# A feed-forward in two phases, with seven half products in place of eight in the product up

## The chip, the cores and the metric

The kernel runs on one core of a Trainium2 chip. The metric is the device time of one execution in microseconds (us). TensorE (PE) multiplies matrices, with its sequencer's weight loads (PEld) beside it; VectorE (DVE), ScalarE (ACT) and GpSimd (POOL) work element by element; SyncE (SP) issues nearly all DMAs. Each engine takes its instructions strictly in the order in which the kernel writes them, and waits on semaphores.

## What is computed

Two layers of a transformer trunk over 1152 tokens (128 context tokens, then 1024 latent ones) of width 1024. Each layer is a mixer (attention and pooling in layer 0, convolution and Fourier mixing in layer 1), an output product, a LayerNorm, and then the gated feed-forward that this change is about:

```python
def conv_ffn(u, w_up, cw, cb, w_down):
    a, g = jnp.split(u @ w_up, 2, axis=-1)
    return (jax.nn.silu(depthwise_conv(a, cw, cb)) * g) @ w_down
...
        u = layer_norm(x) * (1 + sc2) + sh2
        f = conv_ffn(u, w_up[l], ffn_conv_w[l], ffn_conv_b[l], w_down[l])
        x = layer_norm(DEEPNORM_ALPHA * x + g2 * f, ln_g[l, 1], ln_b[l, 1])
```

w_up is 1024 x 5632 and w_down 2816 x 1024, in fp32. The convolution has width 3 over the tokens, context and latent apart.

## The kernel before

Every product is made of three passes: each operand is split into a rounded upper part (an ACT copy, line L905, "hi") and the rest (a DVE subtraction, L1434, "lo"), and hi by hi, hi by lo and lo by hi are added up in PSUM. The 1152 tokens are 9 tiles of 128, or 3 chunks of 384. PSUM has 8 banks of 512 fp32 columns.

The feed-forward of a layer goes over the 2816 channels in 22 blocks of 128, two blocks to a group, 11 groups (`Ffn` on each engine, `ffn` and `ffn_group` on PE). **Up**: for each block, `up_chunk` makes the a rows and the gate rows for three chunks: 2 x 3 x 24 = 144 matmuls of 384 columns (8 pieces of the 1024 channels by 3 passes), by `chunk`, L2106. ACT copies a out of PSUM, DVE does the convolution (L1708 to L1710), ACT the SiLU (L1264), DVE multiplies by the gate rows in PSUM (L1777), and ACT and DVE split h into `hh`. **Down**: after two blocks, `down_half` (L2321) multiplies the h of the group by its 256 rows of w_down, tile by tile and half by half: 18 x 6 = 108 matmuls of 512 columns in PSUM banks 6 and 7 in turn. DVE adds each result to `acc` in SBUF (L1747), 18 additions a group. w_down has been multiplied by the gate row g2 in advance (L1731, L1733), once for context and once for latent tokens.

Before it stands the middle of the layer (`ln_mid` on PE, `ln_act` on ACT, `ln_vec` on DVE, `ln_affine` on POOL): output product tile by tile (L2073), then per tile the residual (DVE L1499, L1502), LayerNorm 1 (DVE statistics, ACT L985, POOL L862 and L864 for gain and shift), LayerNorm 2 (ACT L1004 into `ln_z`), `ln_turn` on PE (8 transposes, L2018), and modulation on ACT (8 instructions, L976), then a hi copy and a lo subtraction into `act_b`. PE starts on the first block of the feed-forward in between: chunk 0 needs tiles 0 to 2, chunk 1 tiles 3 to 5, chunk 2 tiles 6 to 8.

After it, in layer 0, each tile of `acc` goes through two more LayerNorms, a transpose and a modulation while PE does the last group's down and the last blocks of the conditioning product (`end_turn`, `end_block`), then layer 1's input products (`four_chunk`). In layer 1 the last LayerNorm of each tile follows the last down, and its rows are stored.

The order is written out by hand on each engine. Semaphores that matter here: `act_rdy` (tiles split), `h_mul` (h made), `z_rdy` and `mod_done` (LayerNorm 2 and modulation).

## Time and profile before

| | |
|---|---|
| median of 3 runs | 2805.47 us (2804.4 to 2806.04) |
| the profiled execution's span | 2803.4 us |
| PE busy | 2667.1 us, 95% |
| DVE busy | 1510.2 us, 54% |
| ACT busy | 920.3 us, 33% |
| DMA, mean | 70 GB/s |
| up matmuls (L2106, both layers and the input products) | 807.5 + 610.2 us |
| down matmuls (L2321, latent rows) | 501.4 us |

The profiled execution spans 2803.4 us, 2.07 us less than the median of the runs; the sum below is made against the span. A busy PE is not PE at its peak: its records overlap, so the pace is read from the distance between starts. "PEclk" is the clock that TensorE was granted, 1.00 for 2.4 GHz and 0.50 for 1.2 GHz.

### The profile page before, as it was taken

What the parts mean: (1) busy time and instruction counts of PE and PEld (TensorE: products, weight loads), DVE (VectorE), ACT (ScalarE), POOL (GpSimd) and SP (SyncE); (2) the same over time, 40 slices, a digit from 0 to 9 for tenths busy, and PEclk for the clock granted to TensorE, in tenths of its full rate; (3) what the DMA queues carried; (4) which work ended last, traced back from release to release, by engine and by line L of the source; (5) the groups of instructions that cost most, each with busy time, mean ns of one, the idle gap of its engine ahead of it and who ended that gap; (6) DMA issues with size and microseconds to landing.
All of it is one profiled execution on the core that took longest, in us unless ns stands there. A gap on an engine that the chain in (4) does not pass through costs nothing.

```text
span 2803.4 us, 36152 instructions
## 1 busy us (share of the span) xinstructions
PE 2667.1 (95%) x13884; PEld 2380.4 (85%) x13884; DVE 1510.2 (54%) x2157; ACT 920.3 (33%) x1402; POOL 422.0 (15%) x236
## 2 busy tenths in 40 slices
PE   5799899998999999999997999999999999999997
PEld 2487688687999999999995999978899999999995
DVE  2236677656555555555557433356555555555557
ACT  4412677645221222222226411136222222222213
POOL 1060587433000000000007000024000000000003
PEclk7889999999999999999999999999999999999999
DMA  9911100213111111111116212132311111111112
GB/s 330 336 38 36 31 1 1 69 69 136 45 45 37 45 45 39 43 45 45 45 34 257 63 46 67 53 105 87 109 45 45 45 45 45 45 37 40 35 31 83
DMA packets 170992, 196.09 MB, mean 70 GB/s; under 512 B 7098, under 2 KB 125350, under 8 KB 170912
## 3 DMA queue, kind: packets, MB, share of 16 engines
q1 hardware_dynamic: 169844, 194.43, 21.2%
q8 instruction: 53, 0.87, 0.1%
q10 hardware_dynamic: 491, 0.42, 0.1%
q14 instruction: 28, 0.22, 0.0%
q0 software_dynamic: 576, 0.15, 0.0%
HBM read 175.64 MB, written 19.33 MB: 70 GB/s over the span
## 4 chain that ended last, share of the span: by engine, by line
PE 83%; DVE 6%; ACT 4%; issue 3%; DMA 2%; POOL 1%; SPq 0%; ACTq 0%; POOLq 0%; DVEq 0%
PE ps L2106 48%; PE ps L2321 18%; PE ps L2073 5%; DVE small L1634 2%; DMA ada_w<-in_w_ada 2%; PE ps L2056 1%; PE ps L2154 1%; ACT p_exp L1144 1%; PE ps L2212 1%; PE ps L2233 1%; DVE stats L1464 1%; ACT ps L1305 1%; PE ps L2234 1%; PE ps L2018 1%; PE ps L2255 1%
## 5 line engine op out<-in xcount | busy, mean ns | idle before, releaser
L2106 PE MATMUL ps<-act_b,uw 128*128 128x384 f32 x4608 | 807.5, 338 | 8.9 <-DVE act_b L1434 7.4
L2106 PEld LDWEIGHTS ps<-act_b,uw 128*128 128x128 f32 x4608 | 803.6, 189 | 10.7 <-DVE act_b L1434 8.0
L2106 PEld LDWEIGHTS ps<-act_a,uw 128*128 128x128 f32 x3456 | 605.3, 190 | 14.2 <-issue 5.9
L2106 PE MATMUL ps<-act_a,uw 128*128 128x384 f32 x3456 | 610.2, 339 | 6.8 <-DVE act_a L1434 5.3
L2321 PE MATMUL ps<-dw,hh 128*128 128x512 f32 x2112 | 501.4, 397 | 9.1 <-DVE acc L1747 9.1
L2321 PEld LDWEIGHTS ps<-dw,hh 128*128 128x128 f32 x2112 | 397.2, 189 | 111.6 <-DVE acc L1747 9.9
L1747 DVE TENSOR_TENSOR acc<-acc,ps 128x512 f32<-128x512 f32 x360 | 245.8, 686 | 216.7 <-PE ps L2321 216.7
L905 ACT ACTIVATE fa<-ps 128x384 f32<-128x384 f32 (+2 forms) x176 | 67.3, 410 | 839.2 <-PE ps L2106 839.2
L1708 DVE TENSOR_SCALAR ft<-fa,fgrp 128x1153 f32<-128x1153 f32 x44 | 38.7, 880 | 299.0 <-ACT fa L905 284.1
L1434 DVE TENSOR_TENSOR uw<-raw_u,uw 128x1024 fp32r<-128x1024 f32 x112 | 136.6, 1221 | 86.3 <-ACT uw L905 83.0
L849 POOL TENSOR_TENSOR p_low<-p_exp,p_top 128x1536 fp32r<-128x1536 f32 (+1 forms) x50 | 170.9, 3420 | 71.2 <-ACT p_top L905 70.2
L1777 DVE TENSOR_TENSOR fh<-ft,ps 128x384 f32<-128x384 f32 (+2 forms) x176 | 73.9, 450 | 168.4 <-PE ps L2106 160.8
L888 POOL TENSOR_TENSOR acc<-acc,gb_end 128x1024 f32<-128x1024 f32 x9 | 21.3, 2376 | 821.8 <-ACT acc L1285 821.8
L905 ACT ACTIVATE uw<-raw_u 128x1024 fp32r<-128x1024 f32 x112 | 117.8, 1054 | 68.5 <-PE ps L2106 66.2
L905 ACT ACTIVATE hh<-fh 128x384 fp32r<-128x384 f32 x132 | 66.5, 520 | 205.6 <-DVE fh L1777 205.6
L881 POOL TENSOR_SCALAR acc<-acc,stats 128x1024 f32<-128x1024 f32 x9 | 10.8, 1199 | 806.6 <-DVE stats L1472 806.6
L862 POOL TENSOR_TENSOR ln_y<-ln_y,gbm 128x1024 f32<-128x1024 f32 x18 | 43.5, 2417 | 422.9 <-ACT ln_y L985 422.9
L1634 DVE TENSOR_REDUCE small<-ps 128x1 f32<-128x1152 f32 (+1 forms) x72 | 88.7, 1232 | 25.0 <-PE ps L2212 24.3
L1264 ACT ACTIVATE ft<-ft 128x1153 f32<-128x1153 f32 x44 | 51.5, 1171 | 132.7 <-DVE ft L1710 126.8
L1144 ACT ACTIVATE p_exp<-ps 128x1536 f32<-128x1536 f32 (+1 forms) x50 | 71.0, 1421 | 39.4 <-PE ps L2234 39.3
L1639 DVE RECIPROCAL o_inv<-o_raw 64x128 f32<-64x128 f32 x72 | 67.1, 939 | 29.7 <-ACT o_raw L905 28.9
L1434 DVE TENSOR_TENSOR hh<-fh,hh 128x384 fp32r<-128x384 f32 x132 | 73.2, 555 | 17.4 <-ACT hh L905 12.0
(215 smaller groups left out, 3094.2 us busy)
## 6 DMA issues: line engine op xcount, KB each, us to landing
raw_u<-in_w_up SPq DMA_DIRECT2D x88, 512.0 KB, 4.0
ada_w<-in_w_ada SPq DMA_DIRECT2D x52, 512.0 KB, 6.5
raw_d<-in_w_down SPq DMA_DIRECT2D x44, 512.0 KB, 3.7
end_w<-in_w_ada SPq DMA_DIRECT2D x24, 512.0 KB, 7.3
late_w<-in_w_ada SPq DMA_DIRECT2D x20, 512.0 KB, 7.0
raw_u<-in_w_in_odd SPq DMA_DIRECT2D x20, 512.0 KB, 3.9
ln_y<-in_x_all SPq DMA_DIRECT2D x18, 512.0 KB, 4.6
xs<-ln_y SPq DMA_DIRECT2D x18, 512.0 KB, 2.6
```

What stands on the lines that cost most here:

```text
L849: gp.tensor_tensor(p_low[:, s % 3, 0:nb, :], p_exp[:, s % 2, 0:nb, :], p_top[:, s % 3, 0:nb, :].bitcast(F32), ALU.subtract).then_inc(p_lo, 1)
L905: return act.activation(o, i, ACT.Copy)
L1144: act.activation(p_exp[:, s % 2, 0:nb, :], ps[:, 3:3 + nb, :], ACT.Exp).then_inc(exp_done, 1)
L1264: act.activation(ft[:, 1:PADW - 2], ft[:, 1:PADW - 2], ACT.Silu).then_inc(silu_done, 1)
L1434: return v.tensor_tensor(dst, src, hi.bitcast(F32), ALU.subtract)
L1634: v.tensor_reduce(g.peak(h), ps[:, 0:nb, 0:nw], mybir.AxisListType.XY, ALU.max, negate=True).then_inc(mx_done, 1)
L1639: v.reciprocal(o_inv[g.out, cols_], o_raw[g.sum, cols_]).then_inc(inv_done, 1)
L1747: return v.tensor_tensor(a, a, ps[:, 6 + j % 2, :], ALU.add).then_inc(down_added, 1)
L1777: o = v.tensor_tensor(f_h[l][:, s0:s0 + ln], f_t[l][:, p0:p0 + ln], ps[:, 3 + c, s0 - c * CH:s0 - c * CH + ln], ALU.mult)
L2073: mm = pe.matmul(ps[:, 2 * (tile % 3) + h, :], src[:, k, a, tile * P:(tile + 1) * P], wo[l][:, k, w, 512 * h:512 * (h + 1)], start=(k, a, ...
L2106: mm = pe.matmul(out, uw[:, u_slot, w, k, :], src[:, k, a, c * CH:(c + 1) * CH], start=(k, w, a) == (0, 0, 0), stop=(k, w, a) == (KD - 1, ...
L2321: mm = pe.matmul(ps[:, 6 + h, :], hh[l][:, b, a, tile * P:(tile + 1) * P], w_[:, b, w, 512 * h:512 * (h + 1)], start=(b, a, w) == (0, 0, 0 ...
```

## The change

**Up phase.** All 22 blocks of a layer come first, without any down matmuls between them. Call the two halves of the 1024 input channels 1 and 2, and A11, A12 the two halves of a block's a weights, A21, A22 those of its gate weights. For token chunks 0 and 1 the 2 x 2 product is made by seven half products of 12 matmuls (p1 to p7) in place of eight, on sums: S1 = A21 + A22, S2 = S1 - A11, S3 = A11 - A21, S4 = A12 - S2 for the weights (`sums` on DVE), and three sums of halves of the token chunks (`t_ops`, made once per layer, from `ln_u`, which now keeps six tiles). Chunk 2 is made plainly, 24 matmuls for a (F) and 24 for the gate (H). A block is p1, p6, p7, p5, F, p2, p3, p4, H: 132 matmuls for 144. p2, p3 and p4 add into the banks of p1, p5 and p7, after ACT or DVE have read these. DVE makes five sums of 384 columns to get the outputs (U2, U3, G2, C12, G1). For each block there are 8 hi copies on ACT and 8 lo subtractions and 4 sums on DVE of 512 elements a partition; before it was 2 and 2 of 1024. h is stored to DRAM (`h_rows`).

**Down phase.** 66 steps per layer: for each third r of the tokens (3 tiles, 6 banks) the 22 blocks of channels f, 18 matmuls of 512 columns a step, which is the same 1188 as before. The sum stays in PSUM for the whole third. Each step loads 128 rows of w_down (512 KB) and 384 columns of h (192 KB) and splits both again (ACT hi, DVE lo), in 3 raw slots and rings of 3 (third 0) or 4 splits. The gate row, which w_down no longer carries, is applied when a third is read out (`evac`: multiply in PSUM, then ALPHA x added). The LayerNorms, transposes and modulations of tiles 0 to 2 run beside third 1, those of tiles 3 to 5 beside third 2 (`run_down` on each engine, the steps in `end_beside`); tiles 6 to 8 follow the last step. Two blocks of the conditioning product go to steps 39 and 60, the four others behind the last step; their weights have 4 slots for 8. The gate rows of the second residual move from the middle of the layer to steps 8 and 11.

```diff
...
+B_A, B_D, B_E, B_B, B_F, B_H = range(6)
...
+ORDER = ("A11", "A12", "A22", "S2", "S3", "S1", "S4", "A21")
...
+NI = 3 * NF
+RAWS, RING0, RING1 = 3, 3, 4
+TILE_BANKS = ((6, 7), (0, 1), (2, 3), (4, 5), (6, 7), (0, 1), (2, 3), (4, 5), (6, 7))
...
+END_SPOTS = {39: 0, 60: 1}
...
+LAST_ROWS = 4
...
+                def down(self, i):
+                    l, (r, f) = self.l, divmod(i, NF)
+                    if i >= RAWS:
+                        sp.wait_ge(dn_lo, NI * l + i - RAWS + 1)
+                    if r == 0:
+                        sp.wait_ge(h_st[f % 2], 16 * (NG * l + f // 2 + 1))
+                    sp.dma_start(d_raw_of(l, i)[:], dram_rows(t["w_down"][l], f)).then_inc(w_ld[i % RAWS], 16)
+                    sp.dma_start(h_raw[i % RAWS][:], h_rows[l][f * P:(f + 1) * P, r * CH:(r + 1) * CH]).then_inc(w_ld[i % RAWS], 16)
...
+                def run_down(self, beside=lambda i: None):
+                    l = self.l
+                    sp.wait_ge(w_lo, 8 * NF * (l + 1))
+                    for i in range(RAWS):
+                        self.down(i)
+                    self.store(NG - 1, 0)
+                    self.store(NG - 1, 1)
+                    sp.wait_ge(p_h, NF * (l + 1))
+                    gate_rows(l, e_z[l], 5)
+                    for c, row in enumerate((t["ln_g"], t["ln_b"])):
+                        sp.dma_start(gb_end[l][:, c, :], row[l, 1, :].partition_broadcast(P)).then_inc(gb_ld, 16)
+                    self.rows(0)
+                    for i in range(RAWS, NI):
+                        if i in (NF + 18, 2 * NF + 15):
+                            self.rows(i // NF)
+                        beside(i)
+                        self.down(i)
...
+                    n = NI * l
+                    act.wait_ge(w_ld[i % RAWS], 32 * (NF * l + i // RAWS + 1 + (NG * (l + 1) if i % RAWS < 2 else 0)))
+                    if i < RING0:
+                        act.wait_ge(p_h, NF * l + NF - 1)
+                    else:
+                        act.wait_ge(dn_used, n + i - (RING0 if i < NF else RING1) + 1)
+                    copy(d_split_of(i)[:, 0, :], d_raw_of(l, i)[:])
+                    copy(h_split[l][i % RING1][:, 0, :], h_raw[i % RAWS][:]).then_inc(dn_hi, 1)
...
+                def run_down(self, beside):
+                    self.hi(NG - 1, 1, "A21")
+                    for i in range(NI):
+                        self.down(i)
+                        if i == RING0 - 1:
+                            self.block(NG - 1, 1, True)
...
+                        if i in (12, 14):
+                            self.gate(3 + (i - 12) // 2)
+                        if r and j in (3, 4, 5):
+                            self.norm1(3 * (r - 1) + j - 3)
+                        if r and self.l == 0:
+                            if j in (9, 12, 15):
+                                self.modulate(3 * (r - 1) + j // 3 - 3)
+                            if j in (6, 9, 12):
+                                self.norm2(3 * (r - 1) + j // 3 - 2)
...
+                def sums(self, g, b):
+                    base = NF * self.l + b
+                    a11, a12, a21, a22 = (operand(x, False, b) for x in ("A11", "A12", "A21", "A22"))
+                    s1, s2, s3, s4 = (operand(x, False, b) for x in ("S1", "S2", "S3", "S4"))
+                    v.wait_ge(w_lo, total(g, 16, 8 * base + 3))
+                    chain(v.tensor_tensor(s1, a21, a22, ALU.add))
+                    chain(v.tensor_tensor(s2, s1, a11, ALU.subtract))
+                    v.tensor_tensor(s3, a11, a21, ALU.subtract)
+                    v.tensor_tensor(s4, a12, s2, ALU.subtract).then_inc(comb_rdy, 1)
...
+                    at = (g, 1) if b == 0 else (g + 1, 0)
+                    ahead = (lambda *xs: None) if last else lambda *xs: [self.lo(*at, x) for x in xs]
                     if not last:
-                        for j in range(2 * NT):
-                            self.add(g, j)
-
-                def run(self):
-                    self.body(0, False)
+                        self.lo(g, b, "A21")
+                    ahead("A11", "A12", "A22")
+                    if not last:
+                        self.sums(*at)
+                    self.second(g, b)
+                    ahead("S2", "S3", "S1")
+                    self.third(g, b)
+                    self.gate2(g, b)
+                    self.line(g, b)
+                    self.conv(g, b)
+                    ahead("S4")
+                    self.rest(g, b)
+
...
+                def down(self, i):
+                    l, r = self.l, i % RAWS
+                    v.wait_ge(dn_hi, NI * l + i + 1)
+                    lo(d_split_of(i)[:, 1, :], d_raw_of(l, i)[:], d_split_of(i)[:, 0, :])
+                    lo(h_split[l][i % RING1][:, 1, :], h_raw[r][:], h_split[l][i % RING1][:, 0, :]).then_inc(dn_lo, 1)
...
+                def evac(self, tile):
+                    l, slot = self.l, tile % 3
+                    x, y = banks(TILE_BANKS[tile]), e_y[l][:, slot, :].rearrange("p (a n) -> p a n", a=2)
+                    v.wait_ge(dn_done, NT * l + tile + 1)
+                    v.wait_ge(gate_rdy, 4 * l + 4)
+                    chain(v.tensor_tensor(x, x, g_end[l][1 if tile == 0 else 0][:].rearrange("p (a n) -> p a n", a=2), ALU.mult))
+                    v.wait_ge(x_ld[slot], 48 * (2 * l + 2) + 16 * (tile // 3 + 1))
+                    v.scalar_tensor_tensor(y, y, ALPHA, x, ALU.mult, ALU.add).then_inc(dn_evac, 1)
...
+                def run_down(self, beside=lambda i: None):
+                    self.lo(NG - 1, 1, "A21")
+                    for i in range(NI):
+                        self.down(i)
+                        if i == RING0 - 1:
+                            self.block(NG - 1, 1, True)
+                        r, j = divmod(i, NF)
+                        if r:
+                            t0 = 3 * (r - 1)
+                            if j == 2:
+                                self.evac(t0)
+                                self.evac(t0 + 1)
+                            elif j == 3:
+                                self.evac(t0 + 2)
+                            if j in (3, 4, 5):
+                                self.stats1(t0 + j - 3)
+                            if self.l == 0:
+                                if j in (9, 12, 15):
+                                    self.split(t0 + j // 3 - 3)
+                                if j in (6, 9, 12):
+                                    self.stats2(t0 + j // 3 - 2)
...
-            def down_half(g, l, tile, h):
-                j, w_ = 2 * tile + h, dw if tile else dw_ctx
-                if h == 0 and tile % 3 == 0:
-                    pe.wait_ge(h_rdy, g * 6 + (66 * l + 3 + tile // 3 + 1))
-                pe.wait_ge(down_added, g * 18 + (18 * NG * l + j + 1))
-                for b in range(2):
-                    for a, w in PASSES:
-                        mm = pe.matmul(ps[:, 6 + h, :], hh[l][:, b, a, tile * P:(tile + 1) * P], w_[:, b, w, 512 * h:512 * (h + 1)],
-                                       start=(b, a, w) == (0, 0, 0), stop=(b, a, w) == (1, 1, 0))
-                mm.then_inc(down_done, 1)
...
-                            continue
-                        for c in range(NCH):
-                            up_chunk(g, l, u0, b, gate_unit, c)
-                pe.wait_ge(d_split, g * 2 + (d0 + 4))
-                for tile in range(NT):
+                def block(self, g, b):
+                    n, w = (g, b), w_ops[b]
...
+                    self.operands(g, b, 2)
+                    free(a_ev)
+                    self.p1(w)
+                    self.operands(g, b, 4)
+                    pe.wait_ge(summed, sums_until(self.l, g, b - 1, "U2"))
+                    self.p6(w)
+                    self.operands(g, b, 5)
+                    pe.wait_ge(summed, sums_until(self.l, g, b - 1, "G1"))
+                    self.p7(w)
+                    self.operands(g, b, 6)
+                    pe.wait_ge(summed, sums_until(self.l, g, b - 1, "C12"))
+                    self.p5(w)
+                    free(a2_ev)
+                    self.plain(B_F, w["A11"], w["A12"], p_f)
+                    self.p2(w, n)
+                    self.operands(g, b, 7)
+                    self.p3(w, n)
+                    self.p4(w, n)
+                    self.operands(g, b, 8)
+                    free(h_mul)
+                    self.plain(B_H, w["A21"], w["A22"], p_h)
+
...
+                        pe.wait_ge(dn_evac, n + tile - 3)
+                    if tile == 6 and l == 0:
...
+                def run_down(self, beside=lambda i: None):
+                    for r in range(3):
+                        rows = LAST_ROWS if r == 2 else 2
+                        for f in range(NF - rows):
+                            i = r * NF + f
+                            if i in (8, 11):
+                                self.gate(3 + (i - 8) // 3)
+                            beside(i)
+                            pe.wait_ge(dn_lo, NI * self.l + i + 1)
+                            for tile in range(3 * r, 3 * r + 3):
+                                if f == 0:
+                                    self.rows_free(tile)
+                                mm = self.down(i, tile)
+                            mm.then_inc(dn_used, 1)
+                        for tile in range(3 * r, 3 * r + 3):
+                            for i in range(r * NF + NF - rows, r * NF + NF):
+                                if tile == 3 * r:
+                                    pe.wait_ge(dn_lo, NI * self.l + i + 1)
+                                mm = self.down(i, tile)
+                                if i == r * NF + NF - 1:
+                                    mm.then_inc(dn_done, 1)
+                                elif tile == 3 * r + 2:
+                                    mm.then_inc(dn_used, 1)
+                        pe.wait_ge(dn_done, NT * self.l + 3 * r + 3)
+                        pe.sem_inc(dn_used, 1)
+
...
+            def end_beside(i):
+                if i in (30, 33, 36):
+                    end_turn((30, 33, 36).index(i))
+                elif i in (52, 55, 58):
+                    end_turn(3 + (52, 55, 58).index(i))
+                elif i in END_SPOTS:
+                    end_block(END_SPOTS[i])
...
```

On PE, where layer 0 goes from the middle into the first block (`ln_z` is a transposed tile, `wo` the output product). Before:

```order
L2018 MATMUL ps<-con,ln_z 128x128 [waits mod_done,z_rdy]
L2018 MATMUL ps<-con,ln_z 128x128 x7
L2106 MATMUL ps<-act_b,uw 128x384 [waits u_split,h_mul,out_evac,act_rdy]
L2106 MATMUL ps<-act_b,uw 128x384 x23
L2106 MATMUL ps<-act_b,uw 128x384 [waits bank_free0,out_evac,act_rdy]
L2106 MATMUL ps<-act_b,uw 128x384 x23
L2018 MATMUL ps<-con,ln_z 128x128 [waits mod_done,z_rdy]
L2018 MATMUL ps<-con,ln_z 128x128 x7
L2106 MATMUL ps<-act_b,uw 128x384 [waits h_mul,out_evac,act_rdy]
L2106 MATMUL ps<-act_b,uw 128x384 x23
L2018 MATMUL ps<-con,ln_z 128x128 [waits mod_done,z_rdy]
L2018 MATMUL ps<-con,ln_z 128x128 x7
```

and now (`t_0_144` to `146` are the three token sums, `w_S_131` and `132` are S3 and S2, `w_A_129` is A12):

```order
L2341 MATMUL ps<-con,ln_z 128x128 [waits mod_done,z_rdy]
L2341 MATMUL ps<-con,ln_z 128x128 x7
L2628 MATMUL ps<-t_0_144,w_S_131 128x384 [waits t_lo,out_evac]
L2628 MATMUL ps<-t_0_144,w_S_131 128x384 x11
L2628 MATMUL ps<-t_0_145,w_S_132 128x384 [waits w_lo,t_lo]
L2628 MATMUL ps<-t_0_145,w_S_132 128x384 x11
L2341 MATMUL ps<-con,ln_z 128x128 [waits mod_done,z_rdy]
L2341 MATMUL ps<-con,ln_z 128x128 x7
L2628 MATMUL ps<-act_b,w_A_129 128x384 [waits p1_rdy]
L2628 MATMUL ps<-act_b,w_A_129 128x384 x11
L2628 MATMUL ps<-t_0_146,w_A_133 128x384 [waits summed,w_lo,t_lo]
L2628 MATMUL ps<-t_0_146,w_A_133 128x384 x11
```

The chunks of tiles 0 to 5 stood between the transposes before; now a token sum that needs the tiles 3 to 5 stands between tile 6's and tile 7's transposes, twice.

On DVE, where third 0 of layer 0 ends and third 1 begins (`d_ring` and `hs` are the splits of w_down and h; 747 is step 24's). There was no such place before: DVE's adds of a group stood in one run.

```order
L1639 TENSOR_TENSOR d_ring_185<-d_raw_175,d_ring_185 128x1024 [waits dn_hi]
L1639 TENSOR_TENSOR hs_164<-h_raw_172,hs_164 128x384
L2098 TENSOR_TENSOR ps<-ps,g_end_125 128x1024 [waits gate_rdy,dn_done]
L2100 SCALAR_TENSOR_TENSOR ey_189<-ey_189,ps 128x1024 [waits x_ld0,v_step]
L2098 TENSOR_TENSOR ps<-ps,g_end_124 128x1024 [waits gate_rdy,dn_done]
L2100 SCALAR_TENSOR_TENSOR ey_189<-ey_189,ps 128x1024 [waits x_ld1,v_step]
L1639 TENSOR_TENSOR d_ring_186<-d_raw_176,d_ring_186 128x1024 [waits dn_hi]
L1639 TENSOR_TENSOR hs_165<-h_raw_173,hs_165 128x384
L2098 TENSOR_TENSOR ps<-ps,g_end_124 128x1024 [waits gate_rdy,dn_done]
L2100 SCALAR_TENSOR_TENSOR ey_189<-ey_189,ps 128x1024 [waits x_ld2,v_step]
L1669 BN_STATS stats<-ey_189 128x6 [waits dn_evac]
```

The read-out of tiles 0 and 1 (L2098, L2100) stands behind step 24's split, that of tile 2 and its statistics behind step 25's.

On SP, where the down phase of layer 0 begins:

```order
L741 DMA d_raw_177<-in_w_down 128x1024 [waits h_st0]
L742 DMA h_raw_174<-h_rows 128x384
L723 DMA h_rows<-fh_154 128x1152 [waits h_mul]
L723 DMA h_rows<-fh_155 128x1152 [waits h_mul]
L610 DMA ez_191<-ada_parts 8x1024 [waits p_h]
L611 DMA ez_191<-in_b_ada 1x1024
L762 DMA gb_end_187<-in_ln_g 128x1024
L762 DMA gb_end_187<-in_ln_b 128x1024
L750 DMA ey_189<-xs 128x1024 x3
L741 DMA d_raw_175<-in_w_down 128x1024 [waits h_st1,dn_lo]
L742 DMA h_raw_172<-h_rows 128x384
L741 DMA d_raw_176<-in_w_down 128x1024 [waits h_st0,dn_lo]
```

The load of step 3 stands behind the store of the last two blocks of h and behind the rows of the LayerNorm (`ey` is the residual's input, 3 tiles of 512 KB).

## Rows read from the trace of the kernel before

**Rows 1.** The page, part 1: busy time, share and instructions of each engine.

```profile
PE 2667.1 (95%) x13884; PEld 2380.4 (85%) x13884; DVE 1510.2 (54%) x2157; ACT 920.3 (33%) x1402; POOL 422.0 (15%) x236
```

**Rows 2.** The page, part 4: the chain that ended last, by engine.

```profile
PE 83%; DVE 6%; ACT 4%; issue 3%; DMA 2%; POOL 1%; SPq 0%; ACTq 0%; POOLq 0%; DVEq 0%
```

**Rows 3.** PE's timeline, layer 0, middle to feed-forward: start, duration, count, [idle before].

```profile
632.34 1.33 PE L2018 MATMUL ps<-con,ln_z 128*128 128x128 f32 x8 [2.04 <-ACT ln_z L1004]
633.31 12.66 PE L2073 MATMUL ps<-wo,act_b 128*128 128x512 f32 x48
...
672.13 1.09 PE L2018 MATMUL ps<-con,ln_z 128*128 128x128 f32 x8 [1.41 <-ACT ln_z L1004]
678.56 11.19 PE L2106 MATMUL ps<-act_b,uw 128*128 128x384 f32 x48 [5.33 <-DVE act_b L1434]
691.19 25.24 PE L2106 MATMUL ps<-act_b,uw 128*128 128x384 f32 x144 [1.45 <-DVE uw L1434]
716.26 2.95 PE L2321 MATMUL ps<-dw_ctx,hh 128*128 128x512 f32 x12
719.06 22.65 PE L2321 MATMUL ps<-dw,hh 128*128 128x512 f32 x96
741.55 50.09 PE L2106 MATMUL ps<-act_b,uw 128*128 128x384 f32 x288
```

**Rows 4.** Windows: PE, PEld, DVE, ACT, POOL busy; PEclk, DMA share, GB/s.

```profile
634.00:636.00 2.00, 2.00 (x6) 1.54 (x5) 1.82 (x3) 2.00 (x7) 1.43 (x1) 0.50 0.56 215
678.50:684.00 5.50, 5.44 (x17) 5.44 (x18) 0.09 (x2) 0.00 (x0) 0.00 (x0) 0.50 1.02 418
...
716.26:741.55 25.29, 25.29 (x110) 20.24 (x109) 13.26 (x20) 1.47 (x2) 0.00 (x0) 1.00 0.00 1
741.55:791.47 49.92, 49.92 (x289) 49.92 (x288) 26.88 (x31) 14.92 (x22) 0.00 (x0) 1.00 0.22 64
```

**Rows 5.** DVE by shape, 632 to 791.47 us: count, busy us, mean ns, idle.

```profile
L1464 DVE BATCH_NORM_STATS2 stats<-ln_y 128x6 f32<-128x512 f32 x14 | 9.0, 683 | 2.4 <-POOL ln_y L864 2.3
L1434 DVE TENSOR_TENSOR uw<-raw_u,uw 128x1024 fp32r<-128x1024 f32 x7 | 8.5, 1219 | 0.1
...
L1709 DVE SCALAR_TENSOR_TENSOR ft<-fa,fgrp,ft 128x1153 f32<-128x1153 f32 x4 | 5.7, 1421 | 0.1
...
L1434 DVE TENSOR_TENSOR hh<-fh,hh 128x384 fp32r<-128x384 f32 x10 | 5.5, 554 | 1.5 <-ACT hh L905 1.1
```

**Rows 6.** ACT by shape, the same stretch.

```profile
L976 ACT ACTIVATE ln_u<-ps,cols 128x128 f32<-128x128 f32 x40 | 14.5, 467 | 12.4 <-PE ps L2018 12.4
L905 ACT ACTIVATE uw<-raw_u 128x1024 fp32r<-128x1024 f32 x7 | 7.3, 1050 | 0.0
L1004 ACT ACTIVATE ln_z<-ln_y,stats 128x1024 f32<-128x1024 f32 x5 | 6.1, 1227 | 0.0
...
L905 ACT ACTIVATE hh<-fh 128x384 fp32r<-128x384 f32 x11 | 5.5, 520 | 12.4 <-DVE fh L1777 12.4
```

**Rows 7.** POOL by shape, the same stretch.

```profile
L864 POOL TENSOR_TENSOR ln_y<-ln_y,gbm 128x1024 f32<-128x1024 f32 x4 | 13.1, 3265 | 0.3
L862 POOL TENSOR_TENSOR ln_y<-ln_y,gbm 128x1024 f32<-128x1024 f32 x4 | 9.6, 2412 | 21.3 <-ACT ln_y L985 21.3
```

**Rows 8.** PE's timeline, end of layer 0's feed-forward.

```profile
1467.55 2.95 PE L2321 MATMUL ps<-dw_ctx,hh 128*128 128x512 f32 x12
...
1537.77 1.97 PE L2354 MATMUL ps<-con,raw_d 128*128 128x128 f32 x8 [4.62 <-ACT raw_d L1297]
...
1570.87 11.35 PE L2416 MATMUL ps<-chan,f_in 128*128 128x256 f32 x78 [0.27 <-DVE cols L1459]
```

**Rows 9.** PE's timeline, end of the kernel.

```profile
2754.68 2.96 PE L2321 MATMUL ps<-dw_ctx,hh 128*128 128x512 f32 x12
...
2786.32 3.06 PE L2321 MATMUL ps<-dw,hh 128*128 128x512 f32 x12 [1.16 <-DVE acc L1747]
```

**Rows 10.** The page, part 6: count, KB each, us to landing.

```profile
raw_d<-in_w_down SPq DMA_DIRECT2D x44, 512.0 KB, 3.7
```

1355 lines of the change are left out of this document (806 added, 549 removed).

## The prediction, made before the changed kernel had run

> **What bounds the kernel now.** First the shares on the page: PE is busy for 95% of the span, DVE for 54%, ACT for 33% [rows 1], and the chain of work that ended last runs through PE for 83% of it [rows 2]. So PE's matmul count and PE's waits are what count. Next PE's timeline where the loop runs: 288 up matmuls start at 741.55 us and the next down follows 49.92 us later, at a granted clock of 1.00 [rows 3, 4], which is 173.3 ns each; the 108 down matmuls take 25.29 us [rows 3, 4], 234.2 ns each. The loop has no wait between them: DVE is busy for 26.9 of 49.9 us and ACT for 14.9 [rows 4]. The waits are at the seams. Where the middle of the layer hands over to the feed-forward there are gaps of 2.04, 1.41, 5.33 and 1.45 us [rows 3], and behind each long one the clock stands at 0.50 for a while: 2 us later in one window, 5.5 us in another [rows 4], so that 48 down-sized matmuls took 12.66 us for 11.24 at the pace, and 48 up matmuls 11.19 for 8.32 [rows 3]. A gap of 2 us or more therefore costs some 1.4 to 2.9 us besides itself. The change takes work from the loop and makes more and longer seams, so the sum is a saving in the one and a bill for the others.
>
> **The up phase.** 12 matmuls fewer a block, 2 x 22 blocks, 173.3 ns each: 528 x 0.1733 = **-91.5 us**. A block is then 132 x 0.1733 = 22.9 us. Does PE stay the bound? On DVE a 512-column operation takes 0.68 us (statistics, 683 ns), a 384-column one 0.55, a convolution pass 1.42 [rows 5]. A block has 8 subtractions and 4 sums of 512 (8.2 us), 5 sums of 384 (2.8), the convolution and the products with the gate (about 5.5): 16.5 of 22.9 us. On ACT 8 copies of 512 between 0.52 and 1.05 [rows 6], say 0.63, with the evacuations and the SiLU make about 8 us. The tightest hand-over is p3, which needs G2, read from p5's bank. p5 ends 8.3 us into the block, G2 is there at about 9.3, and F and p2 stand between, so PE comes to p3 at 14.6. F's 4.2 us are most of the cover; without it PE would come at 10.4, still 1.1 us late enough, and each microsecond beyond that would cost 44 us in all. I take no wait. One cost has no row. The moving operands of p4, p6 and p7, 36 of the 132, are read as three runs of 128 columns instead of one of 384. The nearest row has contiguous ones at 173.3 ns, which I take; the other end is half that pace, the one PE has at a clock of 0.50 [rows 4]: 36 x 0.173 = 6.2 us a block, 274 us in all. That end is left to a rival.
>
> **The first block, both layers.** After p1 and p5 PE transposes tile 6, and p7 wants a token sum that ACT and DVE make only when tile 6 is modulated. That chain is 1.0 us of transposes [rows 3], the modulation at 2.9 (14.5 us for 5 tiles), two normalisations at 1.23 and a hi copy at 1.05 [rows 6], then a copy of 1536 columns, 1.45, and its subtraction, 1.7 (estimates, from 1.05 and 1.22 for 1024 [rows 5, 6]): 10.6 us of waiting. Behind tile 7's transposes p2 waits for its bank to be read, which stands on ACT behind tile 7's modulation, a normalisation and a third token sum: about 7.5. F waits 5.2 for tile 8 (2.9 + 1.05 + 1.22). With 1 us for p5 and 8 us lost at clock 0.50 behind three long gaps (up to 2.9 each, as above), that is 32 us. Before, the same stretch had gaps of 1.41, 5.33 and 1.45 and 3.2 us of low clock, 11.4 [rows 3]. So +21 a layer, **+42**; ends 28 and 52.
>
> **The start of the down phase.** The same 1188 matmuls a layer at 234.2 ns: 0. The gate product moves (4 instructions of the same kind): 0. The first three steps are loaded ahead. Step 3's load stands on SP behind the store of the last h, which ends with the block, and 3.2 MB go ahead of it or with it; at the 418 GB/s of a queue that is full [rows 4] they take 7.7 us, then 1.05 + 0.52 and 1.22 + 0.55 for the split [rows 5, 6]. PE has three steps of 4.2 us: a gap of about 3.5 and 1.5 at the low clock, **+10** for both layers; ends 2 and 20. The row shows 512 KB transfers reaching 418 GB/s when several are under way [rows 4]. The Trainium skill, "DMA: Bandwidth & Descriptors", section Bandwidth, asks for at least 1 MiB a transfer for 75% of its peak of 435 GB/s; by it these would stay under 326 GB/s, 3.2 MB would take 9.8 us, and this term would be 4 us larger for both layers.
>
> **Steady down steps.** ACT splits in 1.57 us and DVE in 1.77 [rows 5, 6], PE takes 4.2; a 512 KB load lands after 3.7 us [rows 10], and three are under way. 704 KB in 4.2 us is 167 GB/s, below the 418 seen. No wait: 0.
>
> **The two changes of thirds, both layers.** Tile 4 needs tile 0's banks, tile 5 tile 1's. Their read-out stands on DVE behind step 24's split, which needs a ring slot that comes free 1.4 us before the third ends, and ACT's and DVE's 3.3 us: it starts 1.8 us into the new third, and takes 2 x 1.22 (1024 columns [rows 5]) a tile. Tile 4 waits 3.0, tile 5 1.15. Then three steps in a row carry statistics and a normalisation, which go back and forth between DVE and ACT while both queues hold the next splits: 6.75 us a step for 4.2. The lead of the ring goes, and PE waits 2.05 at step 28. In layer 0 the second LayerNorms follow, behind POOL's 2.41 and 3.27 [rows 7], 2.5 at step 29; and twice a transpose, a modulation, a split and a statistics chain stand between two steps' splits (2.9 + 1.05 + 1.23 on ACT alone, and it waits for PE's transposes first): 3.8 each. With the low clock, 21.5 us for each of the two changes in layer 0, 6.5 in layer 1: **+56**; ends 35 and 65. At step 64 of layer 0 SP sends the conditioning weights only after step 60's product: **+5**, ends 0 and 8.
>
> **The ends.** Layer 0: before, 103.3 us from the last up matmul to the Fourier product [rows 8], 77.9 without the 25.3 of down. Now tiles 6 to 8 go one after the other, 21 us for the first chain (read-out 2.4, statistics 2.2, normalisation 1.2, POOL 5.7 [rows 7], statistics and normalisation again 3.4, transposes 1.0, modulation, copy and split 5.2) and about 10 for each more, beside the same input products, and four conditioning blocks share 4 slots: 85.9 by my chain, **+8**, ends -2 and 15. Layer 1: before, 48.7 us from the last up matmul to the end, 23.4 beyond the down's 25.3, with gaps among them like the 1.16 shown [rows 9]. Now only read-out, LayerNorm, gain, shift and store of the last tile, some 17.4: **-6**, ends -9 and -2.
>
> Sum: -91.5 + 42 + 10 + 56 + 5 + 8 - 6 = +23.5. Span 2827 us; on the basis of the median (2.07 more) **2829 us**, 0.8% slower.
>
> **Rivals.** *The ring carries the LayerNorms.* Ring and raw slots let splits run up to four steps, 16.9 us, ahead of PE. If DVE and ACT have that lead and keep it through the steps with a LayerNorm, the changes of thirds cost only the wait for the banks, 4.15 + 1 us, four times: 20 for 56. Then the sum is -12.5, 2793 us, faster. For it: DVE and ACT are half idle over a third. Against it: both wait for each other in strict order, and the lead is shortest just behind a change. It decides where a step with a LayerNorm takes ACT and DVE more than 4.2 us, or less. *The gaps weigh less everywhere*, each term near its cheap end: near the time before. *The token sums are read slowly*: from 5% slower on these 36 matmuls, +14 us, up to +274; with the rest, 2843 and more. Against it: nothing in the trace, since no operand of such a shape is there. *The change doesn't do what it says*, the block keeping 144 matmuls: the order shows 132 on PE, so the least likely; 2920 us.
>
> **Chances.** The forecast 0.50 (2812 to 2852); the ring's lead 0.25 (2780 to 2799); within 0.2% 0.10, which is 5.6 us either way, about what a measurement of this kernel can tell from no change; slow token sums or slower in another way 0.13; faster than 2780 0.02. Faster by over 0.2%: 0.27; within 0.10; slower 0.63. The range takes in both larger cases: 2783 to 2862.
>
> **What would show it.** In the trace of the changed kernel: 132 matmuls a block in 22.9 us without a gap (if 26 or more, the first term is wrong; if p4, p6 and p7 have other durations than p1, the token sums are); gaps of some 11, 7.5 and 5 us in the first block; at the first down steps a gap ended by a DMA; at steps 22 to 36 and 44 to 58 gaps ended by DVE's splits, larger in layer 0 than in layer 1, and the clock at 0.50 behind them. If ACT's modulations stand there and PE has no gap, the second case is right. The prediction fails most easily on the sizes of the last group, since each was added up from a chain of waits.

## The result, and the profile after

The changed kernel takes 2892.86 us (median of 4 runs, 2890.88 to 2900.69), the kernel before 2805.76 (4 runs, 2804.40 to 2807.49): a ratio of 1.0317, 95% interval 1.0301 to 1.0332. That is 3.2% slower; 2829 was forecast, with a range of 2783 to 2862. The profiled execution spans 2898.9 us, 95.5 more than the one before. Some 4 of these arise before the first LayerNorm of the middle, where nothing was changed, and are left aside.

The page, part 1 (engines) and a line of part 2 (the granted clock over 40 slices):

```profile
PE 2632.2 (91%) x13356; PEld 2327.3 (80%) x13356; DVE 1660.9 (57%) x2446; ACT 1087.0 (37%) x1730; POOL 434.6 (15%) x245
...
PEclk7889899997999999999988799999899999999999
```

PE has 528 matmuls fewer than in [rows 1] and is busy for only 35 us less, and 91% of a longer span. So what was saved came back as waits and as a low clock.

PE's timeline in a steady stretch of layer 0 (start, duration, what, count, and idle time before in brackets), and the window of one block (PE, PEld, DVE, ACT, POOL busy, clock, DMA share, GB/s):

```profile
771.77 4.32 PE L2628 MATMUL ps<-t,w_S 128*128 128x384 f32 x24
775.93 2.24 PE L2628 MATMUL ps<-act_b,w_S 128*128 128x384 f32 x12
778.01 6.40 PE L2628 MATMUL ps<-act_b,w_A 128*128 128x384 f32 x36
784.25 2.24 PE L2628 MATMUL ps<-act_b,w_S 128*128 128x384 f32 x12
...
771.00:793.90 22.90, 22.90 (x134) 22.90 (x133) 15.38 (x25) 7.13 (x14) 0.00 (x0) 1.00 0.26 73
```

A block takes 22.9 us without a wait, where two blocks took 49.9 [rows 4]. The 24 matmuls on token sums start 4.16 us before the next group, 173.3 ns each: three runs of 128 columns are read at full pace.

The first block of layer 0, beside [rows 3]:

```profile
655.58 2.25 PE L2628 MATMUL ps<-act_b,w_A 128*128 128x384 f32 x12
665.72 4.21 PE L2628 MATMUL ps<-act_b,w_S 128*128 128x384 f32 x12 [7.90 <-DVE act_b L1639]
669.72 1.70 PE L2341 MATMUL ps<-con,ln_z 128*128 128x128 f32 x8
683.76 4.18 PE L2628 MATMUL ps<-t,w_S 128*128 128x384 f32 x12 [12.34 <-DVE t L1639]
688.20 2.33 PE L2628 MATMUL ps<-t,w_S 128*128 128x384 f32 x12 [0.27 <-DVE w_S L1639]
690.37 1.04 PE L2341 MATMUL ps<-con,ln_z 128*128 128x128 f32 x8
698.41 3.89 PE L2628 MATMUL ps<-act_b,w_A 128*128 128x384 f32 x12 [7.00 <-ACT fp L1002]
...
712.68 13.49 PE L2628 MATMUL ps<-act_b,w_A 128*128 128x384 f32 x60 [5.35 <-DVE act_b L1639]
```

In order: p1, then 7.9 us for p5, tile 6's transposes, 12.3 us for the token sum of p7, 7.0 us for p2's bank, 5.35 us for tile 8 before F. Behind the first three gaps 12 matmuls last 3.9 to 4.2 us, not 2.2. The window behind the first of them shows the clock at 0.50:

```profile
665.70:670.00 4.30, 4.28 (x14) 4.19 (x15) 4.20 (x5) 0.00 (x0) 0.00 (x0) 0.50 0.08 32
```

The down phase of layer 0: its start, and the first change of thirds (from 1316.04), then the same change in layer 1:

```profile
1206.45 12.76 PE L2769 MATMUL ps<-d_ring,hs 128*128 128x512 f32 x54
1224.82 23.92 PE L2769 MATMUL ps<-d_ring,hs 128*128 128x512 f32 x90 [5.61 <-DVE hs L1639]
...
1316.04 21.41 PE L2769 MATMUL ps<-d_ring,hs 128*128 128x512 f32 x84 [2.42 <-DVE ey L2100]
1342.03 6.67 PE L2769 MATMUL ps<-d_ring,hs 128*128 128x512 f32 x18 [4.58 <-DVE hs L1639]
1351.75 4.46 PE L2769 MATMUL ps<-d_ring,hs 128*128 128x512 f32 x18 [3.05 <-DVE hs L1639]
1358.39 4.45 PE L2769 MATMUL ps<-d_ring,hs 128*128 128x512 f32 x18 [2.19 <-DVE hs L1639]
1362.68 1.04 PE L2809 MATMUL ps<-con,ez 128*128 128x128 f32 x8
1363.47 8.61 PE L2769 MATMUL ps<-d_ring,hs 128*128 128x512 f32 x36
1375.79 6.84 PE L2769 MATMUL ps<-d_ring,hs 128*128 128x512 f32 x18 [3.71 <-DVE hs L1639]
...
2671.64 21.18 PE L2769 MATMUL ps<-d_ring,hs 128*128 128x512 f32 x84 [2.40 <-DVE ey L2100]
2697.63 6.43 PE L2769 MATMUL ps<-d_ring,hs 128*128 128x512 f32 x18 [4.81 <-DVE hs L1639]
2707.37 52.95 PE L2769 MATMUL ps<-d_ring,hs 128*128 128x512 f32 x220 [3.31 <-DVE hs L1639]
```

The balance, from such rows, against the prediction's terms (us, both layers):

| | predicted | seen |
|---|---|---|
| up phase, 528 matmuls | -91.5 | -86 |
| first blocks | +42 | +69 |
| start of the down phase | +10 | +15 |
| changes of thirds, step 64 | +61 | +93 |
| end of layer 0 | +8 | +8 |
| tail | -6 | -8 |
| sum | +23.5 | +91 |

The two columns are cut at slightly different places: the -86 is for the 42 blocks behind the first ones, 504 matmuls, and what the 24 others save, 4 us, is inside the +69. Counted as in the prediction, the first blocks cost +73.

Where DVE's time goes at a change of thirds (layer 1): DVE's timeline, then POOL's over the same stretch.

```profile
2682.94 2.23 DVE L1639 TENSOR_TENSOR d_ring<-d_raw,d_ring 128x1024 fp32r<-128x1024 f32 x1 [2.68 <-ACT hs L1002]
2685.10 2.76 DVE L1639 TENSOR_TENSOR hs<-h_raw,hs 128x384 fp32r<-128x384 f32 x1
2687.78 1.27 DVE L1669 BATCH_NORM_STATS2 stats<-ey 128x6 f32<-128x512 f32 x2
...
2697.50 1.27 DVE L1669 BATCH_NORM_STATS2 stats<-ey 128x6 f32<-128x512 f32 x2
...
2681.69 2.40 POOL L981 TENSOR_TENSOR ey<-ey,gb_end 128x1024 f32<-128x1024 f32 x1 [641.57 <-ACT ey L1458]
2684.17 3.26 POOL L983 TENSOR_TENSOR ey<-ey,gb_end 128x1024 f32<-128x1024 f32 x1
```

The statistics of one tile and the next start 9.7 us apart. The split's two subtractions last 2.23 and 2.76 us beside POOL's gain and shift; without POOL such ones take 1.22 and 0.55 [rows 5]. The first ends 1.1 us behind POOL's gain, the second 0.4 us behind its shift, and the shift ends 2.26 us behind the first subtraction, nearly its own time (2.35 at the shortest). So in this trace the two engines work in turn, instruction by instruction. The Trainium skill, "SBUF — State Buffer", section Who interferes with whom, says that the ports which the two share are an exclusive lock, and that a DVE instruction with two inputs in SBUF contends with a GpSimd one that reads SBUF. The trace agrees, with these numbers.

### The profile page after: what moved, and what is told of

Read it like the earlier page. It is cut to its first block and busy times, and to the rows that moved or that the text cites. A ratio compares the mean times of both kernels' runs of the same rounds, so it can differ in the third digit from the quotient of the medians.

```text
span 2898.9 us, 35791 instructions
## 1 busy us (share of the span) xinstructions
PE 2632.2 (91%) x13356; PEld 2327.3 (80%) x13356; DVE 1660.9 (57%) x2446; ACT 1087.0 (37%) x1730; POOL 434.6 (15%) x245
## 5 line engine op out<-in xcount | busy, mean ns | idle before, releaser
L2769 PE MATMUL ps<-d_ring,hs 128*128 128x512 f32 x2376 | 593.2, 411 | 73.1 <-DVE hs L1639 61.4
L2769 PEld LDWEIGHTS ps<-d_ring,hs 128*128 128x128 f32 x2376 | 466.1, 198 | 199.3 <-DVE hs L1639 70.2
L2628 PE MATMUL ps<-act_b,w_A 128*128 128x384 f32 x1584 | 286.7, 340 | 13.0 <-ACT fp L1002 7.6
L2628 PE MATMUL ps<-act_a,w_A 128*128 128x384 f32 x1584 | 285.4, 339 | 13.4 <-ACT fp L1002 8.0
L2628 PEld LDWEIGHTS ps<-act_b,w_A 128*128 128x128 f32 x1584 | 279.4, 191 | 13.9 <-ACT fp L1002 8.2
L2628 PEld LDWEIGHTS ps<-act_a,w_A 128*128 128x128 f32 x1584 | 278.1, 190 | 14.2 <-ACT fp L1002 8.6
L2416 PEld LDWEIGHTS ps<-act_b,uw 128*128 128x128 f32 x1440 | 252.6, 190 | 2.4 <-issue 2.4
L2416 PE MATMUL ps<-act_b,uw 128*128 128x384 f32 x1440 | 253.9, 339 | 0.3 <-PE ps L2769 0.3
L2628 PE MATMUL ps<-t,w_S 128*128 128x384 f32 x1056 | 194.8, 341 | 25.2 <-DVE t L1639 24.7
L2628 PEld LDWEIGHTS ps<-t,w_S 128*128 128x128 f32 x1056 | 187.1, 191 | 26.7 <-issue 26.7
L963 POOL TENSOR_TENSOR ln_y<-ln_y,gbm 128x1024 f32<-128x1024 f32 x18 | 43.1, 2393 | 445.0 <-ACT ln_y L1092 445.0
```

Source lines behind the costliest of these rows:

```text
L963: gp.tensor_tensor(y, y, gb[:, 0, :], ALU.mult).then_inc(g_mul, 1)
L2416: mm = pe.matmul(out, uw[:, u_slot, w, k, :], src[:, k, a, c * CH:(c + 1) * CH], start=(k, w, a) == (0, 0, 0), stop=(k, w, a) == (KD - 1, ...
L2628: mm = pe.matmul(o, w[:, a, k, :], m, start=first and (k, a, i) == (0, 0, 0), stop=last and (k, a, i) == (KH - 1, 1, 0), skip_group_check= ...
L2769: mm = pe.matmul(out, h[:, a, tile % 3 * P:(tile % 3 + 1) * P], d[:, w, 512 * half:512 * half + 512], start=f == 0 and (a, w) == (0, 0), s ...
```

## Experiments

Each is an edit of the changed kernel. All times are medians; the changed kernel stands at 2892.9, the kernel before at 2805.8.

**The start of the down phase.** SP sends the loads of steps 3 to 5 ahead of the last store of h:

```diff
-                    for i in range(RAWS):
+                    for i in range(2 * RAWS):
                         self.down(i)
                     self.store(NG - 1, 0)
...
-                    for i in range(RAWS, NI):
+                    for i in range(2 * RAWS, NI):
```

> SP loads steps 3, 4 and 5 of the down phase before it stores the last two blocks of h and before the LayerNorm's rows. Theory A (the gap at step 3 is the load that stands behind 3.2 MB on SP): in the changed kernel PE idles 5.61 and 4.71 us there and runs 2.8 and 2.3 us at the low clock behind it; all of that goes, 12 to 16 us: 2877 to 2881 us. Theory B (the gap is the split, ACT waiting for the ring slot that PE's first step frees): the gap stays and the time is within 3 us of 2892.9.

2878.6 us, ratio 1.0252 (1.0235 to 1.0269): 14.3 less. PE's timeline where layer 0's down phase starts:

```profile
1205.08 33.77 PE L2769 MATMUL ps<-d_ring,hs 128*128 128x512 f32 x144
```

144 matmuls without the gap: the store and the rows ahead of step 3's load were the cause.

**The read-out of a third.** It is moved ahead of the split of the same step:

```diff
                     for i in range(NI):
+                        r, j = divmod(i, NF)
+                        t0 = 3 * (r - 1)
+                        if r and j == 2:
+                            self.evac(t0)
+                            self.evac(t0 + 1)
+                        elif r and j == 3:
+                            self.evac(t0 + 2)
                         self.down(i)
...
-                            if j == 2:
-                                self.evac(t0)
-                                self.evac(t0 + 1)
-                            elif j == 3:
-                                self.evac(t0 + 2)
```

> DVE reads out tiles 0 and 1 of a third before the split of step 24 (of each third: step 2), and tile 2 before that of step 3. Theory A (PE's 2.4 us gap after tile 3's first six matmuls is the read-out standing behind a split that needs a ring slot freed only 1.4 us before the third's end): the gap goes at all four changes of thirds, with some 1 us of low clock each, 9 to 14 us: 2879 to 2884 us. Theory B (DVE is short of time there in any order, so the split comes later by what the read-out comes earlier): the gap moves on to steps 3 to 5 of the third and the time stays within 4 us of 2892.9.

2877.4 us, 1.0248 (1.0226 to 1.0270): 15.4 less, a little more than the first theory's 9 to 14; the four runs lie further apart than most here, 2872.0 to 2883.5. The gaps of 2.4 are gone; the later ones stay (4.1 and 2.65 us in layer 1).

**POOL's part at the changes of thirds.** The gain and the shift of tiles 0 to 5 are left out in the down phase, so this time is for less work:

```diff
+                    if tile < 6:
+                        gp.sem_inc(g_mul, 1)
+                        gp.sem_inc(x1_rdy, 1)
+                    else:
...
```

> In the down phase the gain and shift of tiles 0 to 5 (two POOL instructions a tile, 2.4 and 3.3 us) are left out, only the semaphores are counted on; the output lacks them. Theory A (DVE's subtractions stand still while POOL works in SBUF: beside it a 1024-column one took 2.2 us for 1.23 and a 384-column one 2.75 for 0.55): DVE's split takes 1.8 us in every step, a step with a LayerNorm 6.6 us for 9.7, and the gaps of 4.8 and 3.3 us at steps 5 and 6 of a third shrink to under 2 in all: 20 to 35 us less, 2858 to 2873 us. Theory B (the long subtractions have another cause, such as the loads that land meanwhile): they stay as long, and the time is within 4 us of 2892.9.

2856.5 us, 1.0165 (1.0145 to 1.0185): 36.4 less, where at most 35 was expected. PE, and DVE's next splits, layer 1:

```profile
2652.87 22.66 PE L2773 MATMUL ps<-d_ring,hs 128*128 128x512 f32 x96 [0.73 <-DVE ey L2104]
2676.81 23.37 PE L2773 MATMUL ps<-d_ring,hs 128*128 128x512 f32 x99 [1.28 <-DVE hs L1643]
...
2656.73 1.28 DVE L1673 BATCH_NORM_STATS2 stats<-ey 128x6 f32<-128x512 f32 x2
...
2661.77 1.23 DVE L1643 TENSOR_TENSOR d_ring<-d_raw,d_ring 128x1024 fp32r<-128x1024 f32 x1 [2.67 <-ACT hs L1006]
2662.91 0.55 DVE L1643 TENSOR_TENSOR hs<-h_raw,hs 128x384 fp32r<-128x384 f32 x1
2663.38 1.28 DVE L1673 BATCH_NORM_STATS2 stats<-ey 128x6 f32<-128x512 f32 x2
```

The subtractions are back at 1.23 and 0.55, and statistics follow each other after 6.65 us (2656.73 to 2663.38), the 6.75 of the prediction. With that, two gaps of 4.8 and 3.3 become one of 1.28. So the 9.7 us are POOL's doing, and in this order of steps they are worth 36 us. The gaps of 3.7 us in layer 0, behind the transposes, stay as they are.

**The same steps, spread.** The LayerNorms go to the third's steps 4, 6 and 8, not 3, 4 and 5, on ACT and DVE:

```diff
-                            if j in (3, 4, 5):
-                                self.stats1(t0 + j - 3)
+                            if j in (4, 6, 8):
+                                self.stats1(t0 + j // 2 - 2)
```

> First statistics and normalisation of a third's tiles go to steps 4, 6 and 8 in place of 3, 4 and 5. Theory A (the three steps in a row, 9.7 us each of DVE and ACT taking turns, use up the splits' lead, and PE's gaps at steps 5 and 6 follow): with 8.4 us of PE for every 9.7 the lead lasts, and the gaps of 4.6 to 5.1 and 3.0 to 3.6 us with 2 us and more of low clock go at all four changes; in layer 0 some of it comes back at step 9, where the second LayerNorms start: 20 to 35 us less, 2858 to 2873. Theory B (PE waits because reloading and splitting is too slow there in any case): within 5 us of 2892.9.

2853.9 us, 1.0165 (1.0149 to 1.0182): 39.0 less, with all the work done, and again above the 35 expected at most. DVE's stretch of 9.7 us is as long as before, but a step without a LayerNorm in between lets the ring refill.

**The second LayerNorms and modulations of layer 0.** The modulations and splits go from steps 9, 12 and 15 of the third to 11, 14 and 17, the second LayerNorms of its last two tiles from 9 and 12 to 11 and 14, on ACT and DVE. PE's transposes stay, and so they are done when ACT comes to the modulation:

```diff
-                            if j in (9, 12, 15):
+                            if j in (11, 14, 17):
                                 self.modulate(3 * (r - 1) + j // 3 - 3)
-                            if j in (6, 9, 12):
-                                self.norm2(3 * (r - 1) + j // 3 - 2)
+                            if j in (6, 11, 14):
+                                self.norm2(3 * (r - 1) + (j - 6) // 4)
```

> In layer 0's thirds 1 and 2 modulation and split go from steps 9, 12, 15 of a third to 11, 14, 17 on ACT and DVE, and the second statistics and normalisation of tiles 1 and 2 from 9, 12 to 11, 14; PE's transposes stay at 8, 11, 14. Theory A (ACT runs three steps ahead of PE and stands 5 to 7 us before each modulation, waiting for transposes that PE has not come to, so the splits behind it come late: gaps of 3.7 us and 2.5 us of low clock, four times): ACT comes to the modulation when the transposes are done, and the four gaps go: 18 to 26 us less, 2867 to 2875 us. Theory B (the work itself is too long, 2.9 and 1.1 on ACT, the statistics, 1.2, before the next split): the gaps move by two steps and stay, time within 4 us.

2876.1 us, 1.0246 (1.0229 to 1.0264): 16.7 less, for 18 to 26. The four gaps of 3.7 us are gone; one of 2.75 stands in the last third.

**The first block: one turn.** Tile 6's transposes go ahead of p5, on PE alone:

```diff
                     self.p1(w)
+                    turn(6)
...
                     self.p5(w)
-                    turn(6)
```

> In the first block of each layer PE transposes tile 6 before the half product p5 in place of after it. Theory A (p7's gap of 12.3 us is the chain that begins with tile 6's transposes, and these stand for 6 us behind p5, which waits 7.9 us for tile 5 though tile 6's LayerNorm is done): the chain begins some 6 us earlier, p5 runs inside it, and each layer gains 4 to 7 us: 2879 to 2885 us. Theory B (the chain is bound by DVE, which has tile 5's sums and tile 8's residual to do in any case): the gap before p7 stays as late, and the time is within 3 us of 2892.9.

2889.5 us, 1.0297 (1.0280 to 1.0314): only 3.3 less, and the intervals of the two ratios overlap. The wait for p5 becomes 5.71 for the turn and 0.20 for p5, and p7 waits 11.2, F 5.3 as before.

**The first block: the token sums earlier.** ACT and DVE make each of the three one step earlier, and so the splits of S2 and A22 stand behind the third (`behind`, on DVE):

```diff
-                    if s == NT - 1:
+                    if s == NT - 2:
                         self.turned(0)
                         self.turned(1)
+                    elif s == NT - 1:
                         self.late_sums()
+                        self.turned(2)
                         self.lo(0, 0, "S2")
                         self.lo(0, 0, "A22")
                     elif s == NT:
-                        self.turned(2)
```

> The token sums, which need tiles 0 to 5 alone, are split one or two steps of the middle earlier: the first two behind tile 5's split, the third and the copy of p1's bank behind tile 6's, on ACT and DVE. Theory A (p7 waits 12.3 us only because its operand stands in ACT's queue behind tile 6's modulation and tile 8's normalisation, and the transposes of tiles 7 and 8 stand on PE behind p7 and p2, so the whole chain to F is that much later): p7's and p2's gaps shrink to under 3 us each and F starts 10 to 17 us earlier in both layers: 2858 to 2873 us. Theory B (the chain tile 6, tile 7, tile 8 through PE, ACT and DVE is what F waits for, at some 14 us a tile, in whatever order the sums are made): the gap moves to the transposes and F, gain under 5 us in all.

2890.5 us, 1.0302 (1.0274 to 1.0331): 2.4 less, no more than the runs differ among themselves. PE's timeline shows the move:

```profile
665.00 2.33 PE L2630 MATMUL ps<-t,w_S 128*128 128x384 f32 x12 [0.26 <-DVE t L1640]
682.00 4.18 PE L2630 MATMUL ps<-t,w_S 128*128 128x384 f32 x12 [14.68 <-DVE w_S L1640]
```

p7's 12.3 us are gone, and p6, the next product, waits 14.7 for S2's split, which stood ahead of the third token sum before.

**The first block: DVE takes the gain and the shift of the middle from POOL**, by two operations of 1024 columns a tile (`ln_vec`):

```diff
-            ln_affine("mid0")
...
+                        v.tensor_tensor(ln_y[:, slot, :], ln_y[:, slot, :], gb_mid[l][:, 0, :], ALU.mult).then_inc(g_mul, 1)
+                        v.wait_ge(g_mul, tile + (NT * i1 + 1))
+                        v.tensor_tensor(ln_y[:, slot, :], ln_y[:, slot, :], gb_mid[l][:, 1, :], ALU.add).then_inc(x1_rdy, 1)
...
```

> Gain and shift in the middle of both layers go from POOL (2.4 and 2.7 to 3.3 us a tile) to DVE (two instructions of 1024 columns, 1.22 each). Theory A (beside POOL the token sums of 512 columns took 2.1 and 2.9 us for 0.68, and the chain from tile to tile pays for POOL's 5.1 us): the sums take 0.7 us each, a tile with sums 13.2 us for 14.4, the gaps before tile 5's transposes (4.2) and p5 (7.9) shrink by 3 to 5 us together, 6 to 14 us in both layers: 2879 to 2887 us. Theory B (DVE is the bound there, and 2.45 us a tile more on it makes tiles 0 to 2 late as well): slower than 2892.9 by up to 15 us.

2892.7 us, 1.0310 (1.0293 to 1.0327): no change. In the changed kernel the sums of a token half (L1701, L1702) last 2.13 and 2.89 us beside POOL (L963, L965), where other sums of this length take 0.68; without POOL they do take 0.68 and 0.69. But DVE then has the two operations itself: p5 waits 4.3 for 7.9, the turn before it 5.3 for 4.2, p7 13.3 for 12.3. The contention was there, and taking it away by this means gains nothing.

**The first block: all three turns early.** PE's order is p1, turn 6, p5, turn 7, p7, turn 8, p6, p2, p4, p3, F, H, and the splits of S2 and A22 go behind the third token sum:

```diff
                     self.p1(w)
+                    turn(6)
...
                     self.p5(w)
-                    turn(6)
+                    turn(7)
...
                     self.p7(w)
+                    turn(8)
...
                     self.p6(w)
-                    turn(7)
...
                     self.p3(w, n)
-                    turn(8)
```

> The first block of the up phase alone is reordered, in both layers. PE's order is p1, turn of tile 6, p5, turn of tile 7, p7, turn of tile 8, p6, p2, p4, p3, F, H, so that all three late tiles are turned as soon as their LayerNorm stands, and the split of S2 and of the gate sum moves on ACT and DVE from the step of p6 to behind the third token sum. Nothing of the computation is left out. Theory A, the chain of the late tiles stands behind the products that wait between the turns, and so F starts late: F starts 13 to 15 us earlier in each layer and the time is 2863 to 2870. Theory B, the chain over DVE and ACT of about 14 us a tile binds F wherever the turns stand, and the products wait in its place: within 5 us of the changed kernel's 2892.9, with the idle time in front of other products.

2874.3 us, 1.0242 (1.0225 to 1.0260): 18.6 less, 9.3 a layer, between the two theories.

```profile
662.23 1.97 PE L2341 MATMUL ps<-con,ln_z 128*128 128x128 f32 x8 [5.72 <-ACT ln_z L1105]
664.39 3.67 PE L2628 MATMUL ps<-act_b,w_S 128*128 128x384 f32 x12 [0.20 <-DVE act_b L1639]
674.42 1.97 PE L2341 MATMUL ps<-con,ln_z 128*128 128x128 f32 x8 [6.36 <-ACT ln_z L1105]
679.23 4.18 PE L2628 MATMUL ps<-t,w_S 128*128 128x384 f32 x12 [2.84 <-DVE t L1639]
686.04 1.97 PE L2341 MATMUL ps<-con,ln_z 128*128 128x128 f32 x8 [2.63 <-ACT ln_z L1105]
689.91 4.18 PE L2628 MATMUL ps<-t,w_S 128*128 128x384 f32 x12 [1.90 <-DVE w_S L1639]
...
700.46 10.56 PE L2628 MATMUL ps<-act_b,w_A 128*128 128x384 f32 x60
```

Now the turns stand 12.2 and 11.6 us apart, which is the LayerNorm chain on DVE and ACT, and F follows without a wait 46.2 us after p1, where it came after 57.1. So the turns queued behind products that wait are one cause, shown by this run: 9.3 us a layer. The other 25 us or so a layer fit a chain of 12 to 14 us a tile with only 12 matmuls, 2.1 us, to put beside it. That the chain is the cause of this rest was not tried by itself.

**F last in every block.** F stands behind p4, so that nothing but p2 stands between G2's source and p3:

```diff
-                    free(a2_ev)
-                    self.plain(B_F, w["A11"], w["A12"], p_f)
                     self.p2(w, n)
...
                     self.p4(w, n)
+                    free(a2_ev)
+                    self.plain(B_F, w["A11"], w["A12"], p_f)
```

> The order of a block on PE is p1, p6, p7, p5, p2, p3, p4, F, H in place of p1, p6, p7, p5, F, p2, p3, p4, H. In the changed kernel G2 is ready 10.1 us into a block and PE comes to p3 at 14.6. Theory A (4.2 us of cover more than is needed): PE comes to p3 at 10.4, no gap, time within 6 us of 2892.9. Theory B (the plain product's place between the four and the three is what keeps PE going, since DVE has subtractions of the next block ahead of the sums): a gap of 0.3 us or more before p3 in each of 43 blocks, 2903 us or more.

3078.0 us, 1.0969 (1.0939 to 1.0999): 185 more. PE, two blocks, and ACT:

```profile
810.88 3.92 PE L2628 MATMUL ps<-act_b,w_S 128*128 128x384 f32 x12 [2.49 <-DVE fv L1997]
...
837.78 3.68 PE L2628 MATMUL ps<-act_b,w_S 128*128 128x384 f32 x12 [2.19 <-DVE fv L1997]
...
821.07 0.94 ACT L1002 ACTIVATE fa<-ps 128x384 f32<-128x384 f32 x3 [12.19 <-PE ps L2628]
```

p3 waits 2.2 to 2.5 us in each block and runs at a low clock behind it; p3 to p3 is 26.9 us for 22.9, so 44 blocks would make 176 of the 185. ACT's copy of chunk 2's a rows waits for F, and DVE's work for the next block stands behind it. The place of the plain product is therefore worth more than all the seven products save.

**Twelve more matmuls a block.** From the second block of a layer on, p1 is made twice, and the first result is overwritten: in 42 of the 44 blocks the old count of matmuls, in the new order.

```diff
+                    self.product(B_A, w["A11"], self.block_x(0, 0), True, True, None)
```

> From the second block on p1 is made twice, 12 matmuls more in 42 blocks, as many as eight half products would have; nothing else is changed. Theory A (PE bounds the up phase, so the matmuls left out gave their whole price): 42 x 12 x 0.1733 = 87 us more, 2978 to 2982 us. Theory B (the up phase is bound by DVE's sums or their waits, and part of the saving was lost there): under 80 us more.

2979.4 us, 1.0618 (1.0589 to 1.0647): 86.6 more for 504 matmuls, 171.8 ns each. A matmul in the steady block costs its 173 ns nearly in full, so the saving is real.

**The repairs together.** First loads, read-out, spread, late and one turn:

> The changes of runs e1_loads, e2_evac, e4_spread, e5_turn and e7_late together. If each of the gaps has its own cause, the gains add up: -14.3 and -15.4 and -39.0 as measured, some -11 and -22 as expected for the two others, 102 us, so 2791 us, a little faster than the kernel before. If the statistics spread over steps 4 to 8 and the later modulations get in each other's way in layer 0, or if the low clock was counted twice, 2800 to 2820 us.

2798.8 us (8 runs), 0.9978 (0.9967 to 0.9989), 94 below the changed kernel; the five alone add up to 89, so they hardly overlap. Then, with the token sums earlier as well, and with the gain and the shift of tiles 0 to 5 on DVE, at the third's steps 5, 7 and 9, in place of POOL:

> c1_all with the earlier token sums of run e8_early, and gain and shift of tiles 0 to 5 on DVE in the down phase (at steps 5, 7 and 9 of a third, in place of POOL). If e8's gain is 20 to 30 us and adds up, and the gaps of 2.5 us at step 9 of layer 1's thirds with their low clock go (6 to 10 us more), 2760 to 2775 us. If the token sums were only moved about, 2788 to 2793.

2792.7 us (7 runs), 0.9954 (0.9940 to 0.9968): 6 less, as without a gain in the first block, whose gaps of 14.7, 4.5 and 5.4 us stand as in the run with the earlier sums. What it gained is in layer 1's down phase: the run before still had a gap of 2.5 us in each third beside POOL, and with the same work on DVE they are gone. Last, with the order of the run with three early turns in place of these token sums. The expectation describes the edits loosely; they are the loads of steps 3 to 5 ahead of the store, the read-out ahead of the split, the LayerNorms at steps 4, 6 and 8, the later modulations, gain and shift of tiles 0 to 5 on DVE, and the three early turns:

> All edits that gained, on top of the changed kernel: the loads as one request each, the read-out of the plain product by both engines, the step of the LayerNorms spread over further steps, the last third's place, the gain and the shift of the first tiles where they were gained before, and the first block in the order of the run with the turns at the front. Theory A of the first block: its saving adds to the 2792.7 of the combination without it, some 20 to 28 us, so 2765 to 2772. Theory B: the first block gives nothing, 2789 to 2796.

2770.2 us, 0.9872 (0.9856 to 0.9888): 35.6 us faster than the kernel before, 1.3%, and inside the first theory's 2765 to 2772. PE's timeline over both changes of thirds of layer 1, to the end of its down phase:

```profile
2520.20 46.29 PE L2780 MATMUL ps<-d_ring,hs 128*128 128x512 f32 x198
2566.79 92.26 PE L2780 MATMUL ps<-d_ring,hs 128*128 128x512 f32 x396 [0.30 <-PE ps L2780]
2659.36 92.28 PE L2780 MATMUL ps<-d_ring,hs 128*128 128x512 f32 x396 [0.30 <-PE ps L2780]
```

No wait is left there. What remains of the 91.5 saved goes to the first blocks (some 25 us a layer) and to a few gaps of layer 0's down phase (1.2, 2.3, 3.2 and 1.0 us).

## Why the prediction was wrong

The direction was right, as was what the change saves and where it pays; the bill was too small by 68 us. By its steps:

- **Up phase, no wait, token sums at full pace:** right. 22.9 us a block is seen, and the run with twelve more prices 504 of the 528 matmuls at 86.6 us. The rival of slow token sums is out, as is the one that the change isn't made.
- **Changes of thirds, +61 for 93:** this step failed, at the term "6.75 us a step". It was added up from durations of DVE operations measured apart from POOL, while POOL's gain and shift stand beside exactly these splits. Measured are 9.7 us. The run that leaves POOL out has 6.65, and there the rest of the sum holds too: from the first matmul of one third to the first of the next are 119.6 us in layer 0 (1305.01 to 1424.65) and 98.2 in layer 1 (2646.43 to 2744.58). Less 396 matmuls at 234.2 ns, and in layer 0 three transposes of 0.8 us and a conditioning block of 1.9, that leaves 22.6 and 5.4 us for a change of thirds. Forecast were 21.5 and 6.5; the changed kernel has 30.5 and 16.1. Step 64 was put at 5 us and waited 1.5. The trace of before could have told, in a row that I didn't use. It gives, of DVE's subtractions in the middle of the layer (600 to 700 us), the shortest, median and longest in ns:

```profile
L1434 DVE TENSOR_TENSOR act_b<-ln_u,act_b x8: 1225/1830/1914, 607.9 to 677.3; 128x1024 f32 x6, 128x1024 fp32r<-128x1024 f32 x2
```

  The six long ones each start less than 2 us after POOL's gain starts; the row I took was an undisturbed one [rows 5]. The transpose gaps of 3.8 us (3.7) and the wait of tile 4 (2.4 for 3.0) were right.
- **First blocks, +42 for 73 (69 in the table):** two terms were too small. p5 was put at 1 us and waited 7.9: its cover, chunk 0 with a and gate, some 9 us, had shrunk to p1's 2.1. That is 14 us for both layers. The other: the chain to p7 was summed with undisturbed subtractions. Beside POOL that of `act_b` lasts 1.98 us for 1.23 and the first of 1536 columns 3.30 for 1.76, and p7's wait was 12.3 for 10.6. F (5.35 for 5.2) and p2 (7.0 for 7.5) were right. The rest is low clock, and a wait of 4.2 us for the turn of tile 5, 2.04 before [rows 3].
- **Start of down, +10 for 15:** mechanism right, as the run with the loads ahead shows. The size was not worked out: 7.7 us for the bytes and 1.57 + 1.77 for the split are 11.0, less than PE's three steps of 12.6, so the gap of 3.5 doesn't follow from the figures beside it. In the trace SP issued the last store of h at 1207.72 us and step 3's first load only at 1211.54, and ACT's copy of it starts at 1221.57, 13.9 us behind the store, not 7.7. By then the DMAs had moved 4.4 MB, not 3.2, at 330 GB/s, not 418. The second window leaves out the time until step 3's load was issued:

```profile
1207.70:1221.00 13.30, 11.52 (x50) 8.93 (x48) 0.00 (x0) 0.00 (x0) 0.00 (x0) 1.00 0.93 330
1211.50:1221.00 9.50, 7.72 (x34) 5.86 (x32) 0.00 (x0) 0.00 (x0) 0.00 (x0) 1.00 1.01 364
```

  At 418 GB/s the 4.4 MB would have taken 10.5 us, so bytes and rate each account for some 2.8 us. The Trainium skill, "DMA: Bandwidth & Descriptors", section Bandwidth, has the rule of 1 MiB a transfer for 75% of peak, which the prediction set beside its own figure as 326 GB/s. The whole window is close to it with 330, but its later part lies above it with 364, so the trace agrees in part only.
- **Ends:** +8 and -6 for +8 and -8, right.
- **p3 and the cover of F:** in the steady blocks it waits nowhere, as forecast (only in the last block of each layer is there a wait, 0.86 and 0.88 us), but the reason that it would be "still 1.1 us late enough" without F was wrong. I moved F and left everything else where it was; in the run G2 comes later too, since ACT and DVE wait for F's result before they turn to the next block.
- **The rival that the ring carries the LayerNorms** decided at 4.2 us a step. At 9.7 it can't; with the load spread it does, and the last combination's layer 1 is that case.

So the first error was one of reading: durations from stretches in which the other engine was idle. The changed kernel's idle time stood at the seams, and 123 us of it went by changes of order and of the engine that does the gain, with every matmul of the change in place.

## What to carry to other kernels

When an operation is moved, take its duration from rows where the same neighbours run, above all DVE operations with two SBUF operands beside POOL. A phase cut in two saves in its loop and pays at its seams: write for each seam what covers each wait, and how much of that cover the change takes along. When a gap is removed by moving one instruction, look at the next one: in the first block one turn ahead and the token sums ahead only moved the wait (3.3 and 2.4 us gained), and moving all three turns gained 18.6.

## What the hardware showed that was not expected

- DVE's subtractions of 384 columns last 0.55 us alone and up to 2.76 beside POOL; sums of 512 0.68 and 2.89. POOL's second operation, the shift, lasts 2.35 us at the shortest and 3.2 to 3.3 beside such a subtraction.
- The price of a gap in clock is uneven. In layer 0's change of thirds the 84 matmuls behind a gap of 2.42 us took 21.4 for 19.7, and 18 behind one of 3.71 took 6.84 for 4.2, but 18 behind one of 3.05 took 4.46, nothing lost. The prediction's 1.4 to 2.9 us for a gap of 2 us or more was right for some of them only.
- 512 KB and 192 KB loads with a store and the row loads among them moved 330 GB/s, with the DMA engines busy for 93%, where the earlier row showed 418 [rows 4]. From the issue of step 3's load on it was 364.
